# Four program blocks joined into one with reordered copies and splits, the own rows' sum moved forward, and no filler products in cross-attention

**Trace summary.** The page is one execution under the profiler, slowest core; times in us unless marked ns, Lnnn a source line. Parts: engine busy times, 40 slices in busy tenths (PEclk is TensorE's granted clock), DMA queues, the critical chain, the costliest instruction groups (busy, mean ns, idle before and its releaser), DMA issues.

```text
span 764.4 us, 11212 instructions; the slowest of 8 cores (758.8 to 764.4 us)
## 1 busy us (share of the span) xinstructions
PE 701.4 (92%) x4796; PEld 569.7 (75%) x4796; DVE 451.9 (59%) x625; ACT 317.0 (41%) x377; POOL 85.6 (11%) x123
## 2 busy tenths in 40 slices
PE   8999999989999999999999999999999997169775
PEld 8898878879899999878888877888889674123221
DVE  4574787866578857765554554455647124766444
ACT  4355566334466666346444444433546112010000
POOL 1500006001000000000000000103120001514310
PEclk9999999999999999999999999999999999555555
DMA  8645555433333344447777986578876992799995
GB/s 266 185 164 184 196 176 209 165 111 111 111 111 111 111 167 165 165 165 238 254 261 246 286 281 213 200 246 243 297 238 222 329 336 107 217 334 337 340 334 205
DMA packets 24338, 165.03 MB, mean 216 GB/s; under 512 B 3165, under 2 KB 3717, under 8 KB 4832
## 3 DMA queue, kind: packets, MB, share of 16 engines
q1 hardware_dynamic: 18672, 128.05, 49.5%
q0 software_dynamic: 5600, 36.25, 14.4%
q10 hardware_dynamic: 16, 0.01, 0.0%
HBM read 164.16 MB, written 0.14 MB: 215 GB/s over the span
## 4 chain that ended last, share of the span: by engine, by line
PE 36%; DMA 12%; DVE 9%; ACT 4%; issue 2%; POOL 0%; ACTq 0%; DVEq 0%
PE psum L167 8%; PE psum L169 8%; PE psum L168 8%; DMA ring<-in_w_stream 5%; DMA own_late_h<-in_experts,expert 4%; DVE wL L163 3%; DMA own_late_l<-in_experts,expert 3%; ACT wH L155 3%; PE psum L1156 2%; PE psum L2406 2%; PE psum L2384 1%; PE psum L1164 1%; PE psum L1758 1%; PE psum L2179 0%; PE psum L2167 0%
## 5 line engine op out<-in xcount | busy, mean ns | idle before, releaser
L163 DVE TENSOR_TENSOR wL<-ring,wH 128x2048 fp32r<-128x2048 f32 x86 | 197.0, 2291 | 161.2 <-ACT wH L155 160.9
L155 ACT ACTIVATE wH<-ring 128x2048 fp32r<-128x2048 f32 x85 | 162.7, 1914 | 170.6 <-PE psum L169 124.8
L167 PE MATMUL psum<-wH,inH 128*128 128x512 f32 (+1 forms) x384 | 147.3, 384 | 1.0 <-DVE wL L163 0.9
L169 PE MATMUL psum<-wH,inL 128*128 128x512 f32 (+1 forms) x384 | 144.7, 377 | 0.0
L168 PE MATMUL psum<-wL,inH 128*128 128x512 f32 (+1 forms) x384 | 144.5, 376 | 0.0
L167 PE MATMUL psum<-inH,wH 128*128 128x256 f32 x360 | 103.5, 288 | 2.8 <-DVE wL L163 1.9
L168 PE MATMUL psum<-inL,wH 128*128 128x256 f32 x360 | 101.8, 283 | 0.0
L169 PE MATMUL psum<-inH,wL 128*128 128x256 f32 x360 | 101.8, 283 | 0.0
L167 PEld LDWEIGHTS psum<-wH,inH 128*128 128x128 f32 x384 | 72.3, 188 | 17.8 <-DVE wL L163 4.3
L169 PEld LDWEIGHTS psum<-wH,inL 128*128 128x128 f32 x384 | 72.3, 188 | 13.6
L168 PEld LDWEIGHTS psum<-wL,inH 128*128 128x128 f32 x384 | 72.4, 188 | 12.4
(11 more groups left out here) (504 smaller groups left out, 1022.2 us busy)
## 6 DMA issues: line engine op xcount, KB each, us to landing
ring<-in_w_stream SPq DMA_DIRECT2D x87, 1024.0 KB, 5.6
own_ring<-in_w_own SPq DMA_DIRECT2D x12, 1024.0 KB, 11.1
ring<-in_w_own SPq DMA_DIRECT2D x4, 1024.0 KB, 14.5
own_beside<-in_w_own SPq DMA_DIRECT2D x3, 1024.0 KB, 9.1
own_late_h<-in_w_own SPq DMA_DIRECT2D x3, 1024.0 KB, 10.0
w<-in_cmp_w POOLq DMA_DIRECT2D x2, 1024.0 KB, 12.1
x<-in_w_own SPq DMA_DIRECT2D x2, 1024.0 KB, 12.1
own_at_w<-in_w_own SPq DMA_DIRECT2D x2, 1024.0 KB, 7.9
```

The costliest lines, as they stand in the source:

```text
L155: act.activation(wH[:, slot, :], ring[:, slot, :], ACT.Copy).then_inc(hi_ready, 1)
L163: dve.tensor_tensor(wL[:, slot, :], ring[:, slot, :], wH[:, slot, :].bitcast(F32), ALU.subtract).then_inc(split_ready, 1)
L167: pe.matmul(out_, lhs[0], rhs[0], start=start, stop=False)
L169: return pe.matmul(out_, lhs[1], rhs[0], start=False, stop=stop)
```

**Starting point.**

| what | value |
| --- | --- |
| median of 3 runs | 763.86 us |
| the profiled execution's own time | 766.17 us |
| its span on the slowest core (core 7) | 764.4 us |
| spans of the 8 cores | 758.8 to 764.4 us |
| TensorE matmul, busy | 701.4 us (92%) |
| VectorE, busy | 451.9 us (59%) |
| ScalarE, busy | 317.0 us (41%) |
| moved by DMA | 165.03 MB, mean 216 GB/s |

**Computes.**

```python
def first_block(x, ...):
    h = rms_norm(x, norm1_gain[layer])
    proj = h @ w_in[layer]
    hq, hf, hi, hg, sq, sk, sv, ga, gb = split_cols(proj, IN_SPLITS)
    o_hg = hgrn2_mixer(hq, hf, hi, lower_bounds[layer])
    o_hg = rms_norm(o_hg, hg_out_norm[layer]).reshape(b, s, HG_WIDTH)
    o_hg = o_hg * jax.nn.sigmoid(hg.astype(jnp.float32))
    y_hg = o_hg.astype(x.dtype) @ w_hg_out[layer]
    ...
    o_sb = stick_breaking(q, k, v).transpose(0, 2, 1, 3).reshape(b, s, SB_WIDTH)
    y_sb = o_sb.astype(x.dtype) @ w_sb_out[layer]
    mixed = jax.nn.sigmoid(ga) * y_hg + jax.nn.sigmoid(gb) * y_sb
    x = x + mixed @ w_o[layer]
    h2 = rms_norm(x, norm2_gain[layer])
    gate, up = split_cols(h2 @ w_ffn_in[layer], (FF_HIDDEN, FF_HIDDEN))
    return x + (jax.nn.silu(gate) * up) @ w_ffn_out[layer]

def cross_attn(hn, memn, wq, wk, wv, wo):
    q = (hn @ wq).reshape(B, T, XA_HEADS, XA_DH) * (XA_DH ** -0.5)
    k = (memn @ wk).reshape(B, M, XA_HEADS, XA_DH)
    v = (memn @ wv).reshape(B, M, XA_HEADS, XA_DH)
    s = jnp.einsum('bqhd,bmhd->bhqm', q, k).astype(jnp.float32)
    p = jax.nn.softmax(s, axis=-1).astype(v.dtype)
    o = jnp.einsum('bhqm,bmhd->bqhd', p, v).reshape(B, T, XA_HEADS * XA_DH)
    return o @ wo
```

**Patch.** The four blocks become one: three `with nc.Block` lines are taken out, and what stood between the blocks is indented into the one that is left (most of the diff's lines, not shown). Where engines met at a boundary there are now waits on semaphores. In the recurrence the copy of the turned keys comes before the second gate's high part, and the masked scores before its low part. The turning of the recurrence's output and the slab of gate `SIG_GA` move behind the first scores of stick-breaking attention. At the outputs the high part of the next slab comes before the rounding of the mixed rows, and the low part before the wait for that rounding. The own rows' sum over squares moves ahead of a small slab on TensorE, its mean ahead of the diagonals on VectorE, and the copy `last_norm.row` behind the next low part. Four of the fillers there become one, and all 13 in cross-attention are taken out.

```diff
@@ the recurrence
-        end_slabs(n_win)
+            end_slabs(n_win)
...
-        with nc.Block(no_gpsimd_drain=True) as block:
             @block.sync
...
                     for h in range(HH):
                         i = t * HH + h
+                        if i % 4 == 0:
+                            pe.wait_ge(bank_read, gates_read - (3 if i < HH else 1) + i // 4 % 2)
                         mm = pe.transpose(by4(0, 4)[:, i, :], fk[:, h * T + t * P:h * T + (t + 1) * P], ident[:, :])
                 mm.then_inc(ke_turned, 1)
+                pe.wait_ge(qk_turned, 5)
...
-                pe.wait_ge(bank_read, gates_read + 4)
-                for t in range(NT):
-                    pe.wait_ge(o_scaled, t + 1)
-                    for h in range(HH):
-                        mm = pe.transpose(by4(4, 4)[:, h * 2 + t, :], hO[:, t * HH + h, :], ident[:, :])
-                mm.then_inc(o_turned, 1)
-                gate_slab(pe, SIG_GA, 0)
 
             @block.scalar
             def _(act):
                 act.preload_act_table_set(SIGMOID_SET)
-                split_hi(act, SIG_HG + 1)
                 act.wait_ge(ke_turned, 1)
                 act.activation(keN, by4(0, 4), ACT.Copy).then_inc(keN_ready, 1)
+                split_hi(act, SIG_HG + 1)
...
             @block.vector
             def _(dve):
-                split_lo(dve, SIG_HG + 1)
                 dve.wait_ge(sc_done, 1)
+                dve.wait_ge(pool_chain.sem, state["scores_cleared"])
                 dve.copy_predicated(scT[:, :, :], hmask[:, :].bitcast(U32).unsqueeze(1).to_broadcast([P, NT * HH, P]),
                                     by4(4, 4)).then_inc(scT_ready, 1)
+                split_lo(dve, SIG_HG + 1)
@@ stick-breaking attention
-        with nc.Block(no_gpsimd_drain=True) as block:
...
+                pe.wait_ge(o_copied, NT)
                 z(0)
+                pe.wait_ge(bank_read, gates_read - 1)
+                for t in range(NT):
+                    pe.wait_ge(o_scaled, t + 1)
+                    for h in range(HH):
+                        mm = pe.transpose(by4(4, 4)[:, h * 2 + t, :], hO[:, t * HH + h, :], ident[:, :])
+                mm.then_inc(o_turned, 1)
+                gate_slab(pe, SIG_GA, 1)
+                pe.wait_ge(Sp_ready, 4)
                 z(1)
                 gate_slab(pe, S_IDLE, 0)
                 for g in range(NGRP):
                     r(g)
-                    if g >= 1:
-                        pe.wait_ge(bank_read, gates_read + g)
+                    pe.wait_ge(bank_read, gates_read + g)
...
                 act.preload_act_table_set(LN_EXP_SET)
+                act.wait_ge(ms_ready, NT)
                 logs(0)
+                gate_copy(act, SIG_GA, 1)
                 logs(1)
@@ the outputs
...
             @block.tensor
             def _(pe):
+                pe.wait_ge(so_out, NGRP - 1)
                 project(pe, s_hg + N_EARLY_OUT, 4 - N_EARLY_OUT, turned_slab, src_b, read=out_banks)
                 pe.wait_ge(out_split, 3)
+                pe.wait_ge(bank_read, out_banks)
                 project(pe, s_sb, 4, turned_slab, src_in, before=4 - N_EARLY_OUT, read=out_banks)
+
+            def round_mix(act, i):
+
+                act.wait_ge(mix_ready, i + 1)
+                act.activation(flat(src_b[0], i), flat(mix, i), ACT.Copy).then_inc(mix_hi, 1)
...
                     split_hi(act, s + 1)
+                    if s > s_sb:
+                        round_mix(act, s - 1 - s_sb)
                     if s == s_hg + N_EARLY_OUT:
+                        act.wait_ge(so_out, NGRP)
                         split_os.hi(act)
...
-                    if s >= s_sb:
-                        i = s - s_sb
-                        act.wait_ge(mix_ready, i + 1)
-                        act.activation(flat(src_b[0], i), flat(mix, i), ACT.Copy).then_inc(mix_hi, 1)
...
                         dve.wait_ge(sig_ready, 2)
+                    else:
                         for e in range(N_EARLY_OUT):
                             dve.tensor_tensor(flat(mix, e), proj[:, SIG_HG + e, :], proj[:, SIG_GA + e, :], ALU.mult)
...
+                split_lo(dve, s_sb + 1)
                 for i in range(4):
-                    split_lo(dve, s_sb + i + 1)
                     dve.wait_ge(slab_used, s_sb + i + 1)
...
                     dve.sem_inc(bank_read, 1)
+                    split_lo(dve, s_sb + i + 2)
                     dve.wait_ge(mix_hi, i + 1)
...
                     split_hi(act, s_wo + i + 1)
+                    if i == 0:
+                        round_mix(act, 3)
...
-                split_lo(dve, s_wo + 1)
                 split_lo(dve, s_wo + 2)
@@ the own rows' sum
                 mm.then_inc(slab_used, 1)
+                mix_norm.sum(pe, 6)
                 one(SL_SMALL, small_slab)
                 last_norm.spread(pe, all_ones[:, :], last_diag, 5)
-                mix_norm.sum(pe, 6)
-                keep_warm(pe, 2, 7)
                 mix_norm.turn(pe, 6)
-                keep_warm(pe, 2, 7)
+                keep_warm(pe, 1, 7)
                 one(SL_SW, turned_slab)
...
                 split_lo(dve, s_w2 + 1)
+                mix_norm.mean(dve, 6)
                 last_norm.diags(dve, last_diag)
-                mix_norm.mean(dve, 6)
-                last_norm.row(dve, last_row[:, :], 5)
                 mix_norm.scale(dve)
                 split_lo(dve, s_w2 + 2)
+                last_norm.row(dve, last_row[:, :], 5)
                 mix_norm.gain(dve, 6)
@@ cross-attention, on TensorE
                 turn_memory(3)
-                keep_warm(pe, 1, 1)
                 pe.wait_ge(X_["qkT_ready"], 2)
...
                 mm.then_inc(A_["s_done"], 1)
-                keep_warm(pe, 4, 3)
                 pe.wait_ge(A_["exp_ready"], NG + 1)
...
                 mm.then_inc(A_["t_done"], 1)
-                keep_warm(pe, 1, 3)
                 pe.wait_ge(M_["ready"], 2 + 4)
...
-                keep_warm(pe, 2, 5)
                 for i in range(4):
...
-                keep_warm(pe, 1, 5)
                 pe.wait_ge(O_["rows_copied"], 2)
                 turn_rows(pe, xo_, 6).then_inc(O_["rows_turned"], 1)
-                keep_warm(pe, 1, 7)
                 pe.wait_ge(O_["rowsT_ready"], 2)
                 own_project(pe, S_WO, lambda k: head(oT[:, k % 2, :], k // 2), 0)
-                keep_warm(pe, 2, 1)
                 ffn_norm.turn_raw(pe, 2)
-                keep_warm(pe, 1, 1)
                 ffn_norm.sum(pe, 3)
```

More of the change, by code:

```diff
@@ L769, in build @@
[L769 to L774, removed]
@@ L920, in build @@
[L920 to L929, removed]
@@ L930, in build @@
[L930 to L937, removed]
@@ L938, in build @@
-        gates_read = state["banks"]
-        out_split = sem("mixer_output_split")
-        with nc.Block(no_gpsimd_drain=True) as block:
+            end_slabs(5)
+            hg.close()
+            sbx = ExitStack()
+            osT = sb("osT", [P, SH // 2, T], ctx=sbx)
+            to_line("src_b", sbx)
+            src_b = [sb(n, [P, KD, T], F32R, ctx=sbx) for n in ("inH2", "inL2")]
+            sbk = ExitStack()
+            sba = ExitStack()
+            C3 = 3 * P
+            NH_G, N_SETS = 2, 3
@@ new lines, in build @@
+            za = sb("za", [P, N_SETS, NH_G, C3], ctx=sba)
+            N_HALVES = 2
+            sp_H, sp_L = (sb(n, [P, N_HALVES, NH_G, C3], F32R, ctx=sba) for n in ("sp_hi", "sp_lo"))
+            upper_r = sb("neg_upper_r", [P, P], F32R, ctx=sba)
+            half_of = lambda v, g: v[:, g % N_HALVES, :, :]
+            by_group = lambda at: proj[:, at:at + 5, :].rearrange("p a n -> p (a n)")[:, 0:N_SETS * NH_G * C3] \
+                .rearrange("p (g h c) -> p g h c", g=N_SETS, h=NH_G)
+            wa = by_group(0)
@@ new lines, in build @@
+            banks_of = lambda g: 2 + NH_G * (g % N_SETS)
+            scores_of = lambda g: psum[:, banks_of(g):banks_of(g) + NH_G, 0:C3]
+            of = lambda v, g: v[:, g % N_SETS, :, :]
+            z_done, l_ready, spm_ready, r_done, w_ready, a_ready, so_done, so_out = (
+                sem(n) for n in ("sb_z_done", "sb_log_ready", "sb_softplus_ready", "sb_logw_done", "sb_logw_ready",
+                                 "sb_weights_ready", "sb_o_done", "sb_o_out"))
+            NGRP = SH // NH_G
@@ L1379, in build @@
-        SC_BANK, PTC_BANK = (7, 4), (2, 7)
-        c_scores = lambda g: psum[:, 2 + g, 448:448 + NCMP]
-        with nc.Block(no_gpsimd_drain=True) as block:
+            end_slabs(NGRP + 1)
+            sba.close()
+            sbk.close()
+            mx = ExitStack()
+            mix = sb("mix", [P, KD, T], ctx=mx)
+            mix_ready, mix_hi = sem("mix_ready"), sem("mix_rounded")
+            s_hg, s_sb, s_wo = FIRST_SLAB["hg_out"], FIRST_SLAB["sb_out"], FIRST_SLAB["w_o"]
+            flat = lambda t, i: t[:, 2 * i:2 * i + 2, :].rearrange("p a t -> p (a t)")
@@ new lines, in build @@
+            part = lambda i: proj[:, SIG_GB + i, :]
```

(177 more changed lines are left out.)

400 lines of the change are left out of this document (110 added, 290 removed).

**Predicted.** TensorE was taken to bound the kernel wherever the change acts, so removed waits come off almost whole. Terms summed to 9.0 us, taken as 8.6 us as some waits may reopen: 755.3 us, 8 in 10 between 752.5 and 759 us.

**After the run.** Run time went down by 1.1%.

The changed kernel took 754.74 us (median of 4 runs, 753.68 to 755.85), the kernel before 763.82 us on the same chip (4 runs, 762.48 to 764.2). The ratio is 0.9887, 95% interval 0.9874 to 0.9900: 9.1 us faster, forecast was 755.3 us. In some executions the cores of one die show a lower granted clock than the others and take some per cent longer; the medians and ratios given from here on leave those executions out. The profiled execution's spans go from 746.2 to 753.7 us (758.8 to 764.4 before).

The account below looks back on a forecast made before the run.

Parts of the forecast that it names:

- First and second boundary with the waits around them: From 150 us on: block stops and waits for copied keys, masked scores and last gate copy go; 2.9 and 1.7 us.
- The stops at the boundaries: TensorE's stops between blocks come off whole: the first within 2.9 us, the second 1.0 us, the third 0.8 us.
- The outputs: Third boundary 0.8 us, wait before the second output product's first slab 0.3 us, small waits behind splits some 0.7 us.
- The own rows' sum: Last projection: its third split ends near 547.6 us, where TensorE waited until 549.9 us; 2.3 us.
- The fillers: Cross-attention: the fillers run inside waits that outlast them; 0.3 us.
- The rival, the clock falling to half in cross-attention: Without fillers, clock falls at 624 us; products to 645 us cost some 12 us more: 767 us. Slower: 0.07.

**Why the prediction was right, and where its steps missed.**

**The cause.** The kernel is 9.1 us faster because TensorE, which bounds it, waits less for copies and splits in the queues of ScalarE and VectorE, and no longer stops between program blocks. The largest part is the order at the output products: with it alone undone, the stretch from the last stick-breaking product to the turned x took 51.9 us on every core and not 48.9 (52.2 before the change). The second is the order in the recurrence: undone alone, the stretch from the turned keys to the softplus sums took 57.9 us and not 55.2, and 57.5 us on cores whose clock didn't fall. The join of the blocks alone is worth some 1.75 us by the same stretches. The Trainium skill, page "Perfetto Trace Analysis", section "Optimization Strategy", gives the same way of working: find the gaps on the bounding engine, then "determine how to make those dependencies start sooner, or complete faster". The traces agree: the waits between 277 and 330 us (four for low parts, 1.4 us in all, and the third boundary's 0.8 us) are gone in the changed kernel.

**Likely range and direction: right.** 755.3 us was forecast, 754.74 measured. But the sum of 9.0 us held because a term that was too small and others that were too large made up for each other.

**First and second boundary with the waits around them, forecast 2.9 and 1.7 us.** The stop at the first boundary gave 1.15 us (1.38 us between two products became 0.23), and the stretch up to the softplus sums went from 57.8 to 55.2 us, 2.6 us; 3.75 us together where 4.6 were forecast. Two things were mis-sized. 0.5 us of the wait for the masked scores stays. And the first scores were meant to fill 0.7 us of waiting for a gate copy: put back behind the gate slab they cost only 0.2 us, since VectorE's chain from the freed slab to the softplus parts ends last and leaves TensorE 0.4 us of a new wait.

**The stops at the boundaries, counted at their full length (one within the 2.9 us, then 1.0 and 0.8 us): by the join alone right at the second only.** With the blocks joined and every order as before, the whole time shows no gain (ratio 0.9993, 0.9955 to 1.003), and the stretches show 1.75 us. A boundary stop is worth its length only as far as the next wait ends earlier too. Behind the first, TensorE came 1.15 us earlier to state products whose keys ScalarE copied only 0.3 us earlier, and waited 1.9 us where it had waited 1.0. Behind the second, 1.28 us between two products became 0.21 and stayed won. At the third, 0.87 us went, and 0.55 us came back as later starts of the slabs behind it. In the changed kernel the new orders remove the waits that took this back. Whether these orders would gain as much with the four blocks kept, no run shows.

**The outputs, forecast 0.8 + 0.3 + 0.7 = 1.8 us: too small, 3.3 us measured.** The mechanism was right, and the idle times of the profile's rows were taken at face value. An idle time of 0.55 us stood for 0.81 us from start to start, and one slab began late, 0.39 us and not 0.12 us behind the product before it, without a row in the list of waits. The Trainium skill's page "Perfetto Trace Analysis", section "Tensor Engine Instruction (MATMUL, LD_WEIGHTS)", says that TensorE's end times are computed and not observed; by that the trace agrees, as products of 0.28 us follow each other every 0.12 us.

**The own rows' sum, forecast 2.3 us: right on some cores only.** The stretch from the last projection's first product to the bias line's product went from 18.9 to 17.5 us in the median of the changed kernel's cores; over all cores of five kernels with the new order and three with the old one the means are 17.4 and 19.4 us. The forecast took the time at which the slab is rounded as fixed. Where it is early, VectorE's split starts 2.5 us sooner (8.1 us behind the projection's first product against 10.6, on one core), and the stretch shrinks by 2.5 us. On others the landing now ends last, and their split waits up to 3.0 us for a slab rounded late. On the core from which the forecast was read, the rounding ended 8.2 us behind that product before and 9.3 us after, and the gain was 1.25 us.

**The fillers, forecast 0.3 us: right in size.** 0.5 us in the stage, and with all 13 put back the kernel took 754.64 us, no measurable difference.

**The rival, the clock falling to half in cross-attention (767 us): it didn't happen on any core that was at full clock.** There the granted clock stayed at 1.00 with 3.44 us of work in 5 us. On two cores of another kernel without fillers, already at 0.81, it fell further (means of 0.60 and 0.70 in 5 us) and cost 0.75 us beside two cores with fillers, which held 0.81; one execution of each kernel is no more than a sign. The mechanism is real elsewhere: with the recurrence's old order in one block, TensorE worked 0.13 us of 2 us and its clock fell from 1.00 to 0.50 on five of eight cores, and one core's stretch to the softplus sums grew to 61.2 us. The Trainium skill's page "TensorE: Matmul & The Clock Gate", section "What's actually happening", calls the throttled state the default, which activity releases; the rows agree, with 0.50 behind the thin stretch and 1.00 again from 170 us on, after dense products.

**What to carry to other kernels.**

Before taking out a barrier, ask what the bounding engine will wait for next, and whether that ends any earlier; if not, the barrier's idle time only changes its name, and one longer wait was here followed by a lower clock as well. In a helper engine's queue, put what the bounding engine waits for ahead of what it needs one slab later. Measure parts of a change by stretches between the same products on all cores: most of them repeat here to 0.1 us where whole times scatter by microseconds, and one that doesn't, like the own rows' 16.4 to 20.2 us, points at something outside TensorE's queue.

**What was not expected of the hardware.**

- A wait of TensorE costs more than its idle time in the rows: 0.81 us for 0.55 us shown, and 3.0 us for four waits that add up to 1.6 us and a fifth late start that has no row.
- A wait of 1.9 us, behind short products, was followed by half the clock on five and on four of eight cores in two kernels; waits of 1.0, 1.0 and 0.9 us within ten microseconds, as before the change, on none, nor was 0.44 us of work in 2.0 us in cross-attention on the changed kernel's eight cores. Why some cores fell and others didn't stays open.
- The same 1 MB load landed early enough on one core and some 3 us too late on another of the same execution, and a stage that now waits for it differs by 3.8 us between cores (16.4 to 20.2 us).
